# The modulation products and the norm means of a two-part block, moved from VectorE to TensorE

## Chip, core and metric

The kernel runs on one core of one Trainium2 chip. The metric is the device time of one execution in microseconds. It was 3975.23 us before the change, the median of three runs (3972.05 to 3977.29).

## What is computed

A sequence of 512 positions and 1024 features passes through two layers of a first block (hybrid mixer, cross attention over a memory of 256 positions, convolved feed-forward; each followed by a layer norm), then through a second block that is steered by a condition vector. Cut to what matters here:

```python
for l in range(DEPTH):                       # DEPTH = 2
    h = hybrid_mixer(x, ...)
    x = layer_norm(ALPHA * x + h, ln1_g[l], ln1_b[l])
    h = memory_cross_attention(x, mem, x_wq[l], x_wkv[l], x_wo[l])
    x = layer_norm(ALPHA * x + h, ln2_g[l], ln2_b[l])
    h = conv_ffn(x, f_w_up[l], f_conv_k[l], f_conv_b[l], f_w_down[l])
    x = layer_norm(ALPHA * x + h, ln3_g[l], ln3_b[l])
```

The second block needs, for each of its two layers and two places, the product of silu(c) (1024 values) with a 1024 x 3072 matrix of `mod_w_2`: 12 pieces of 1024 results in all, kept as columns in the tile `modulations`. They depend on nothing that the first block computes.

## The kernel before

Activations are kept transposed: the tile `x_t` holds features on 128 partitions in 8 tiles of 512 positions. A weight product is split for accuracy: activations into a high and a low part, and each weight tile by GpSimd into `w_high` and `w_low` (lines L200 and L202). A *unit* (the function `unit`) is one tile of 128 outputs: for each of its K blocks of 128 inputs three matmuls of 512 columns (L215 to L217), so 24 for K = 8. The results go in turn to two banks of the PSUM tile `gemm`. A *pair* (`unit_pair`, L252 to L254) interleaves the first two units of a stage.

Raw weights come from memory through the ring `w_raw` of four slots. SyncE issues the loads in the order of the program; each waits until the load four places before it has been read (`raw_free`). A split tile has a ring of two, so GpSimd begins on a tile when the unit two before is done.

In `conv_ffn` the modulation work rides along. The function `extra` is called after each of the first 48 units of a layer: 24 up units, 8 down units of K = 8, 16 up units. Each call loads one 128 x 1024 tile of `mod_w_2` in the same ring and has it consumed by `mod_unit`: VectorE multiplies it by one value of silu(c) per partition and adds it to the two banks of the PSUM tile `outs` (L420, L423). After eight such tiles ScalarE copies the sum to `work` (L432), and at the next call `mod_out` has TensorE sum over the partitions with eight matmuls of one column each, and VectorE copies eight columns out (L446). Between these steps the up units' results go through the convolution and gate: ScalarE L500, VectorE L505 and L508 for each half, then VectorE's product L525, ScalarE's high part L531 and VectorE's low part L535. `extra` stands ahead of the convolution of its own unit in each engine's program. The down units of K = 4 that follow the 48th call are 12 matmuls long.

In each of the three layer norms of a layer, the mean over features is made from the eight tiles as they appear: VectorE adds each finished tile to a running sum (`mean_part`, L586), and one float32 matmul with a constant matrix makes the mean. `mean_part` is called after each of the eight output units of `w_mix_out` (24 matmuls each), `x_wo` (12) and the last part of `f_w_down` (30).

All engines run the same Python program and wait for each other by counting semaphores. Every operation written through the helper `mm` has the line L296 in the profile.

## Time and profile before

| | before |
|---|---|
| median of 3 runs | 3975.23 us |
| profiled execution, device time | 3972.05 us |
| its span | 3970.2 us |
| granted TensorE clock, mean | 0.954 of full |
| TensorE matmuls busy | 3627.1 us (91%) |
| TensorE weight loads busy | 2804.4 us (71%) |
| VectorE busy | 1697.9 us (43%) |
| ScalarE busy | 1013.3 us (26%) |
| GpSimd busy | 1861.6 us (47%) |

The span is the profiled stretch; the device time adds 1.85 us around it. Matmuls are pipelined and a busy time counts their overlap once, while the duration of a single one holds its passage through the array. So the price of a matmul in a stream is read from the distance of starts and not from its duration. PE is TensorE, PEld its weight loads, DVE VectorE, ACT ScalarE, POOL GpSimd, SP SyncE.

### The profile page before, as it was taken

The page shows a single profiled execution, that of the slowest core. Times are in us where ns is not written, and L with a number is a line of the kernel's source. Part 1 is how long each engine was busy: PE and PEld are TensorE (multiplying, and loading weights), DVE is VectorE, ACT ScalarE, POOL GpSimd, SP SyncE. Part 2 cuts the span into 40 slices and gives each one's busy share as a digit, 9 for nine tenths or more (in the row PEclk, how much of TensorE's full clock was granted, in tenths as well). Part 3 has the DMA queues.
Part 4 walks back from the last instruction along what each step waited for, and adds up shares of the span by engine and source line. Part 5 has one row for each costly group of instructions (what it writes and reads, how often), then busy time and mean ns, then how long its engine had stood idle before and what let it go on. Part 6 is the DMA issues. An engine that isn't in the chain of part 4 may idle for free.

```text
span 3970.2 us, 43969 instructions
## 1 busy us (share of the span) xinstructions
PE 3627.1 (91%) x17537; PEld 2804.4 (71%) x17537; DVE 1697.9 (43%) x2437; ACT 1013.3 (26%) x1955; POOL 1861.6 (47%) x1218
## 2 busy tenths in 40 slices
PE   7899987999989998879998799999899989989998
PEld 5677765787766776758776576776688757757886
DVE  3454434756234544246562454233633143225332
ACT  1244213312033342232121454233210023212011
POOL 3334462565633435525555243433466533345664
PEclk8999999999989999999999799999899989989998
DMA  4111231655321222216553122221233322122332
GB/s 125 54 54 54 86 100 48 182 172 162 98 60 55 59 59 83 83 54 185 170 159 86 43 72 59 70 59 52 84 96 91 90 65 63 40 77 74 96 90 69
DMA packets 578690, 345.13 MB, mean 87 GB/s; under 512 B 15935, under 2 KB 561976, under 8 KB 578488
## 3 DMA queue, kind: packets, MB, share of 16 engines
q1 hardware_dynamic: 574541, 337.34, 29.2%
q10 hardware_dynamic: 3947, 4.99, 0.4%
q8 instruction: 140, 2.29, 0.3%
q14 instruction: 62, 0.51, 0.0%
HBM read 340.14 MB, written 2.14 MB: 86 GB/s over the span
## 4 chain that ended last, share of the span: by engine, by line
PE 79%; DVE 8%; ACT 5%; POOL 3%; issue 2%; DMA 2%; SPq 0%; ACTq 0%; POOLq 0%; DVEq 0%
PE gemm L215 21%; PE gemm L216 20%; PE gemm L217 20%; PE outs L296 6%; PE scores L296 5%; POOL w_low L202 2%; PE gemm L252 1%; DMA w_raw<-in_f_w_up 1%; PE scores L1414 1%; PE gemm L253 1%; PE gemm L254 1%; POOL w_high L200 1%; DVE work L1403 1%; ACT tiles L630 1%; DVE tiles L525 1%
## 5 line engine op out<-in xcount | busy, mean ns | idle before, releaser
L200 POOL CAST w_high<-w_raw 128x1024 fp32r<-128x1024 f32 (+3 forms) x585 | 551.0, 942 | 1999.8 <-PE gemm L217 1573.5
L202 POOL TENSOR_TENSOR w_low<-w_raw,w_high 128x1024 fp32r<-128x1024 f32 (+3 forms) x585 | 1236.8, 2114 | 46.8
L215 PE MATMUL gemm<-x_high,w_high 128*128 128x512 f32 x2584 | 1044.7, 404 | 65.6 <-POOL w_low L202 45.9
L216 PE MATMUL gemm<-x_low,w_high 128*128 128x512 f32 x2584 | 1021.8, 395 | 0.0
L217 PE MATMUL gemm<-x_high,w_low 128*128 128x512 f32 x2584 | 1021.1, 395 | 0.0
L215 PEld LDWEIGHTS gemm<-x_high,w_high 128*128 128x128 f32 x2584 | 495.3, 192 | 187.7 <-POOL w_low L202 62.4
L215 PE MATMUL gemm<-split_tiles,w_high 128*128 128x512 f32 (+1 forms) x1456 | 574.1, 394 | 25.1 <-DVE split_tiles L535 9.5
L217 PEld LDWEIGHTS gemm<-x_high,w_low 128*128 128x128 f32 x2584 | 493.6, 191 | 107.9
L216 PEld LDWEIGHTS gemm<-x_low,w_high 128*128 128x128 f32 x2584 | 494.6, 191 | 103.2 <-issue 3.4
L216 PE MATMUL gemm<-split_tiles,w_high 128*128 128x512 f32 (+1 forms) x1456 | 564.4, 388 | 0.0
L217 PE MATMUL gemm<-split_tiles,w_low 128*128 128x512 f32 (+1 forms) x1456 | 563.9, 387 | 0.0
L215 PEld LDWEIGHTS gemm<-split_tiles,w_high 128*128 128x128 f32 x1456 | 276.7, 190 | 97.3 <-issue 12.0
L217 PEld LDWEIGHTS gemm<-split_tiles,w_low 128*128 128x128 f32 x1456 | 275.7, 189 | 61.7
L216 PEld LDWEIGHTS gemm<-split_tiles,w_high 128*128 128x128 f32 x1456 | 276.4, 190 | 58.0 <-issue 0.5
L1713 ACT ACTIVATE work<-gemm 128x512 f32<-128x512 f32 x64 | 38.3, 598 | 499.2 <-PE gemm L217 488.3
L1724 DVE TENSOR_TENSOR split_tiles<-work,split_tiles 128x512 fp32r<-128x512 f32 x64 | 157.7, 2465 | 2.9
L296 PE MATMUL outs<-tiles,mats 128*32 128x128 f32 (+1 forms) x968 | 98.7, 376 | 59.2 <-ACT tiles L602 27.1
L296 PE MATMUL scores<-tiles 64*128 64x512 f32 (+6 forms) x564 | 132.7, 500 | 13.4 <-DVE tiles L1301 5.2
L500 ACT ACTIVATE work<-gemm,layer_params 128x512 f32<-128x512 f32 x88 | 68.1, 776 | 284.1 <-PE gemm L217 276.8
L1755 DVE TENSOR_TENSOR tiles<-tiles,gemm 128x512 f32<-128x512 f32 x48 | 33.0, 687 | 238.4 <-PE gemm L217 238.4
L296 PEld LDWEIGHTS outs<-work,tiles 128*64 128x64 f32 (+1 forms) x1312 | 96.0, 150 | 48.9 <-issue 34.5
L296 PE MATMUL outs<-work,tiles 128*64 128x128 f32 (+4 forms) x1312 | 125.5, 293 | 3.9 <-ACT work L2210 3.9
(344 smaller groups left out, 3680.5 us busy)
## 6 DMA issues: line engine op xcount, KB each, us to landing
w_raw<-in_mod_w SPq DMA_DIRECT2D x96, 512.0 KB, 3.7
w_raw<-in_mlp_w SPq DMA_DIRECT2D x96, 512.0 KB, 4.0
w_raw<-in_w_in SPq DMA_DIRECT2D x88, 512.0 KB, 3.8
w_raw<-in_f_w_up SPq DMA_DIRECT2D x88, 512.0 KB, 5.0
w_raw<-in_e_w_in SPq DMA_DIRECT2D x48, 512.0 KB, 3.9
w_raw<-in_o_w_in SPq DMA_DIRECT2D x30, 512.0 KB, 3.9
w_raw<-in_w_branch SPq DMA_DIRECT2D x48, 256.0 KB, 2.7
w_raw<-in_mlp_w SPq DMA_DIRECT2D x32, 384.0 KB, 3.2
```

The lines of the kernel that those rows point to most:

```text
L200: me.pool.tensor_copy(WH[:, h, 0:n], W32[:, s, 0:n]).then_inc(sem["pool_done"], 1)
L202: me.pool.tensor_tensor(WL[:, h, 0:n], W32[:, s, 0:n], WH[:, h, 0:n].bitcast(F32), ALU.subtract).then_inc(sem["w_split"], 1)
L215: me.pe.matmul(o, wh, hi, start=begin and k == 0, stop=False)
L216: me.pe.matmul(o, wh, lo, start=False, stop=False)
L217: mm = me.pe.matmul(o, wl, hi, start=False, stop=end and k == K - 1)
L252: me.pe.matmul(G[:, bank, :], wh, hi, start=k == 0, stop=False)
L253: me.pe.matmul(G[:, bank, :], wh, lo, start=False, stop=False)
L254: last = me.pe.matmul(G[:, bank, :], wl, hi, start=False, stop=k == K - 1)
L296: return me.eng.matmul(o, l, r, start=start, stop=stop)
L500: me.act.activation(acc, o, ACT.Identity, bias=c["f_conv_b"][:, tile:tile + 1], scale=kc[1]).then_inc(sem["act_step"], 1)
L525: me.dve.tensor_tensor(h, ga, gb, ALU.mult).then_inc(sem["dve_step"], 1)
L1724: me.dve.tensor_tensor(lo, h, hi.bitcast(F32), ALU.subtract).then_inc(sem["dve_step"], 1)
```

## The change

A modulation tile is now consumed by TensorE. Four float32 matmuls take its 1024 columns in quarters of 256. The stationary operand is one column of silu(c), repeated 32 times (the new tile `c_columns`, 128 x 8 x 32, filled once at the start); quarter j goes to output partitions 32j to 32j+31, so each of the 32 rows of a quarter holds the same sum. Eight tiles accumulate in PSUM, and the two banks of `outs` take turns. For a result VectorE copies 256 columns out, TensorE transposes them in two halves, and VectorE picks every 32nd column. ScalarE has no part in it any more. A slot of the ring is freed by TensorE's count `w_read`.

The running sum of a norm's mean is gone: eight float32 matmuls with the constant matrix accumulate in PSUM, that of tile j-1 after unit j, and the last two after the last unit.

```diff
--- before.py
+++ after.py
@@ -136,6 +136,7 @@
         T2 = sb("work", [P, 8, S])
         scale_rows = sb("scales", [P, P])
         MD = sb("modulations", [P, 96])
+        c_wide = sb("c_columns", [P, KD, 32])
         G = ctx.enter_context(nc.psum_tensor("gemm", [P, 2, S], F32))
         Q = ctx.enter_context(nc.psum_tensor("scores", [P, 4, S], F32))
         O = ctx.enter_context(nc.psum_tensor("outs", [P, 2, S], F32))
@@ -407,43 +408,38 @@
         def mod_unit(me, l, i, free):
 
             which, piece, k = i // 24, i % 24 // KD, i % KD
-            acc = O[:].rearrange("p t n -> p (t n)")
+            half = (i // KD) % 2
             s_, landed = fetch(me, a["mod_w_2"][l, which][k * P:(k + 1) * P, piece * D:(piece + 1) * D]
                                .rearrange("p (k n) -> p k n", n=P), KD * P, P)
-            read = me.tick("dve_step")
-            me.raw_free[s_] = ("dve_step", read)
-            if me.dve:
-                me.dve.wait_ge(w_landed[s_], landed)
+            read = me.tick("w_read")
+            me.raw_free[s_] = ("w_read", read)
+            if me.pe:
+                me.pe.wait_ge(w_landed[s_], landed)
                 if k == 0:
-                    me.dve.wait_ge(sem["dve_step"], free)
-                    me.dve.wait_ge(sem["act_step"], me.mod_kept if i else me.c_ready)
-                    me.dve.tensor_scalar(acc, W32[:, s_, :], c_act[:, 0:1], None, ALU.mult).then_inc(sem["dve_step"], 1)
-                else:
-                    me.dve.wait_ge(sem["dve_step"], me.mod_last)
-                    me.dve.scalar_tensor_tensor(acc, W32[:, s_, :], c_act[:, k:k + 1], acc, ALU.mult,
-                                                ALU.add).then_inc(sem["dve_step"], 1)
-            me.mod_last = read
-            if k == KD - 1:
-                me.mod_kept = me.tick("act_step")
-                if me.act:
-                    me.act.wait_ge(sem["dve_step"], read)
-                    if i >= KD:
-                        me.act.wait_ge(sem["pe_step"], me.mod_summed)
-                    me.act.activation(T2[:, 4:6, :], O[:], ACT.Copy).then_inc(sem["act_step"], 1)
+                    me.pe.wait_ge(sem["dve_step"], free)
+                for j in range(4):
+                    last = mm(me, O[32 * j:32 * j + 32, half, 0:256], c_wide[:, k, :],
+                              W32[:, s_, 256 * j:256 * j + 256], k == 0, k == KD - 1)
+                last.then_inc(sem["w_read"], 1)
             return read
 
         def mod_out(me, l, i, read):
 
-            n = 48 * l + 8 * (i // KD)
-            me.mod_summed, made = me.tick("pe_step"), me.tick("dve_step")
+            half, n = (i // KD) % 2, 48 * l + 8 * (i // KD)
+            kept, turned, made = me.tick("dve_step"), me.tick("pe_step"), me.tick("dve_step")
+            if me.dve:
+                me.dve.wait_ge(sem["w_read"], read)
+                me.dve.tensor_copy(T[:, 2, 0:256], O[:, half, 0:256]).then_inc(sem["dve_step"], 1)
             if me.pe:
-                me.pe.wait_ge(sem["act_step"], me.mod_kept)
-                for t in range(8):
-                    last = mm(me, Q[:, 0, t:t + 1], T2[:, 4 + t // 4, t % 4 * P:t % 4 * P + P], M["ones"][:, 0:1])
+                me.pe.wait_ge(sem["dve_step"], kept)
+                for h in range(2):
+                    last = me.pe.transpose(Q[:, 0, h * P:(h + 1) * P], T[:, 2, h * P:(h + 1) * P], M["ident"])
                 last.then_inc(sem["pe_step"], 1)
             if me.dve:
-                me.dve.wait_ge(sem["pe_step"], me.mod_summed)
-                me.dve.tensor_copy(MD[:, n:n + 8], Q[:, 0, 0:8]).then_inc(sem["dve_step"], 1)
+                me.dve.wait_ge(sem["pe_step"], turned)
+                me.dve.tensor_copy(MD[:, n:n + 8].rearrange("p (j h) -> p h j", h=2),
+                                   Q[:, 0, 0:256].rearrange("p (h c) -> p h c", h=2)[:, :, 0:P:32]
+                                   ).then_inc(sem["dve_step"], 1)
             return made
 
         def ring(k):
@@ -578,18 +574,15 @@
 
         def mean_part(me, j, added):
 
-            total = T[:, 13, :]
-            if j > 0:
-                summed = me.tick("dve_step")
-                if me.dve:
-                    me.dve.wait_ge(sem["dve_step"], added)
-                    me.dve.tensor_tensor(total if j == KD - 1 else O[:, 0, :], X[:, 0, :] if j == 1 else O[:, 0, :],
-                                         X[:, j, :], ALU.add).then_inc(sem["dve_step"], 1)
+            if me.pe and j >= 1:
+                me.pe.wait_ge(sem["dve_step"], me.mean_next)
+                mm(me, O[:, 0, :], M["mean"], X[:, j - 1, :], j == 1, False)
+            me.mean_next = added
             if j == KD - 1:
                 me.mean_made = me.tick("pe_step")
                 if me.pe:
-                    me.pe.wait_ge(sem["dve_step"], summed)
-                    mm(me, O[:, 0, :], M["mean"], total).then_inc(sem["pe_step"], 1)
+                    me.pe.wait_ge(sem["dve_step"], added)
+                    mm(me, O[:, 0, :], M["mean"], X[:, j, :], False, True).then_inc(sem["pe_step"], 1)
 
         def square_part(me, j, tile, ready):
 
@@ -2957,10 +2950,14 @@
                 marked[k] = high
             low_part(KD - 1)
             layer_columns(me, 0)
-            me.c_ready = me.tick("act_step")
+            silu, wide = me.tick("act_step"), me.tick("dve_step")
             if me.act:
                 me.act.wait_ge(sem["c_landed"], 32)
                 me.act.activation(c_act, c_act, ACT.Silu).then_inc(sem["act_step"], 1)
+            if me.dve:
+                me.dve.wait_ge(sem["c_landed"], 32)
+                me.dve.wait_ge(sem["act_step"], silu)
+                me.dve.tensor_copy(c_wide[:], c_act.unsqueeze(2).broadcast_to([P, KD, 32])).then_inc(sem["dve_step"], 1)
             if True:
                 for l in range(DEPTH):
                     first_layer(me, l)
```

TensorE's queue at the first modulation result, layer 0, before. `gemm` lines are a unit's matmuls; `scores<-mats,work` is the sum over partitions:

```order
L216 MATMUL gemm<-x_low,w_high 128x512
L217 MATMUL gemm<-x_high,w_low 128x512
L296 MATMUL scores<-mats,work 128x1 x8
L215 MATMUL gemm<-x_high,w_high 128x512
L216 MATMUL gemm<-x_low,w_high 128x512
```

The same place now; `c_columns` is the stationary operand of a modulation tile:

```order
L217 MATMUL gemm<-x_low,w_high 128x512
L218 MATMUL gemm<-x_high,w_low 128x512
L436 MATMUL scores<-mats,tiles 128x128 x2
L297 MATMUL outs<-w_raw,c_columns 32x256 x4
L216 MATMUL gemm<-x_high,w_high 128x512
L217 MATMUL gemm<-x_low,w_high 128x512
```

Two transposes stand for the eight one-column matmuls, and behind every unit of the 48 stand four matmuls of 256 columns. Behind the opening pair stand eight in a row.

VectorE's queue at the same result, before, from the convolution of the unit before last on:

```order
L505 SCALAR_TENSOR_TENSOR work<-gemm,layer_params,work 128x511
L508 SCALAR_TENSOR_TENSOR work<-gemm,layer_params,work 128x511
L423 SCALAR_TENSOR_TENSOR outs<-w_raw,params,outs 128x1024
L505 SCALAR_TENSOR_TENSOR work<-gemm,layer_params,work 128x511
L508 SCALAR_TENSOR_TENSOR work<-gemm,layer_params,work 128x511
L525 TENSOR_TENSOR tiles<-work 128x512
L535 TENSOR_TENSOR split_tiles<-tiles,split_tiles 128x512
L446 COPY modulations<-scores 128x8
L420 TENSOR_SCALAR outs<-w_raw,params 128x1024
L505 SCALAR_TENSOR_TENSOR work<-gemm,layer_params,work 128x511
```

And now:

```order
L501 SCALAR_TENSOR_TENSOR work<-gemm,layer_params,work 128x511
L504 SCALAR_TENSOR_TENSOR work<-gemm,layer_params,work 128x511
L501 SCALAR_TENSOR_TENSOR work<-gemm,layer_params,work 128x511
L504 SCALAR_TENSOR_TENSOR work<-gemm,layer_params,work 128x511
L521 TENSOR_TENSOR tiles<-work 128x512
L531 TENSOR_TENSOR split_tiles<-tiles,split_tiles 128x512
L432 COPY tiles<-outs 128x256
L440 COPY modulations<-scores 128x2x4
L501 SCALAR_TENSOR_TENSOR work<-gemm,layer_params,work 128x511
L504 SCALAR_TENSOR_TENSOR work<-gemm,layer_params,work 128x511
```

The instructions over 1024 columns (L420, L423) are gone, and a copy of 256 columns (L432), for which TensorE's transposes wait, stands behind the gate product and the low part of the tile before (L525 and L535 before, L521 and L531 now).

TensorE's queue at the end of `w_mix_out`, layer 0, before; `mats` is the constant matrix:

```order
L215 MATMUL gemm<-x_high,w_high 128x512
L216 MATMUL gemm<-x_low,w_high 128x512
L217 MATMUL gemm<-x_high,w_low 128x512
L296 MATMUL outs<-tiles,mats 128x512
L215 MATMUL gemm<-split_tiles,w_high 128x256
```

And now:

```order
L216 MATMUL gemm<-x_high,w_high 128x512
L217 MATMUL gemm<-x_low,w_high 128x512
L218 MATMUL gemm<-x_high,w_low 128x512
L297 MATMUL outs<-x_t,mats 128x512 x2
L216 MATMUL gemm<-split_tiles,w_high 128x256
```

Two matmuls with `x_t` stand there for the one with the sum, and one more stands behind each of the six units before.

## Rows read from the trace of the kernel before

**Rows 1.** The page's chain that ended last: share of the span by engine.

```profile
PE 79%; DVE 8%; ACT 5%; POOL 3%; issue 2%; DMA 2%; SPq 0%; ACTq 0%; POOLq 0%; DVEq 0%
```

**Rows 2.** Table of stages: us of each engine, granted clock, DMA share, GB/s.

```profile
core 0: us, PE busy (x) PEld busy (x) DVE busy (x) ACT busy (x) POOL busy (x), PEclk, DMA share, GB/s
700.00:1090.00 390.00, 375.56 (x1655) 306.20 (x1653) 206.25 (x218) 66.25 (x96) 234.02 (x151) 0.98 0.52 156
1780.00:2170.00 390.00, 372.33 (x1643) 302.54 (x1642) 208.39 (x228) 69.13 (x99) 229.12 (x149) 0.99 0.51 150
707.00:713.00 6.00, 5.68 (x18) 4.50 (x19) 5.16 (x6) 0.77 (x2) 3.62 (x3) 0.72 0.84 232
819.00:825.00 6.00, 5.80 (x25) 4.80 (x26) 2.79 (x4) 0.00 (x0) 3.53 (x3) 1.00 0.83 257
```

**Rows 3.** Line of time, TensorE, first modulation result: start us, us, what, idle before.

```profile
746.95 0.40 PE L217 MATMUL gemm<-x_high,w_low 128*128 128x512 f32 x1
747.19 1.84 PE L296 MATMUL scores<-mats,work 128*128 128x1 f32 x16
...
749.21 0.40 PE L216 MATMUL gemm<-x_low,w_high 128*128 128x512 f32 x1
```

**Rows 4.** Line of time, GpSimd, three casts of up weights in the first convolution stage.

```profile
720.28 1.04 POOL L200 CAST w_high<-w_raw 128x1024 fp32r<-128x1024 f32 x1 [1.92 <-PE gemm L217]
725.72 1.04 POOL L200 CAST w_high<-w_raw 128x1024 fp32r<-128x1024 f32 x1 [1.92 <-PE gemm L217]
...
815.35 1.04 POOL L200 CAST w_high<-w_raw 128x1024 fp32r<-128x1024 f32 x1 [5.09 <-DMA w_raw<-in_f_w_up]
```

**Rows 5.** Line of time, VectorE and TensorE, end of the first convolution stage.

```profile
1089.53 0.69 DVE L564 SCALAR_TENSOR_TENSOR x_t<-x_t,gemm 128x512 f32<-128x512 f32 x1 [5.57 <-PE gemm L217]
1090.26 0.69 DVE L586 TENSOR_TENSOR tiles<-outs,x_t 128x512 f32<-128x512 f32 x1
1091.00 1.12 PE L296 MATMUL outs<-tiles,mats 128*128 128x512 f32 x2 [1.50 <-DVE tiles L586]
```

**Rows 6.** Line of time, VectorE, around the first modulation result.

```profile
740.74 1.28 DVE L423 SCALAR_TENSOR_TENSOR outs<-w_raw,params,outs 128x1024 f32<-128x1024 f32 x1
...
747.27 2.07 DVE L535 TENSOR_TENSOR split_tiles<-tiles,split_tiles 128x512 fp32r<-128x512 f32 x1 [0.70 <-ACT split_tiles L531]
```

**Rows 7.** Line of time, TensorE: one group of four 32-column matmuls, then two groups.

```profile
3123.34 0.39 PE L217 MATMUL gemm<-split_tiles,w_low 128*128 128x512 f32 x1
3123.66 0.43 PE L296 MATMUL outs<-tiles,mats 128*32 128x128 f32 x8
...
3124.35 0.39 PE L216 MATMUL gemm<-split_tiles,w_high 128*128 128x512 f32 x1
...
3456.90 0.39 PE L217 MATMUL gemm<-x_high,w_low 128*128 128x512 f32 x1
3457.22 0.65 PE L296 MATMUL scores<-tiles,mats 128*32 128x128 f32 x16
...
3458.14 0.40 PE L216 MATMUL gemm<-x_low,w_high 128*128 128x512 f32 x1
```

**Rows 8.** Line of time, TensorE: two waits in the first convolution stage.

```profile
707.32 0.50 PE L215 MATMUL gemm<-x_high,w_high 128*128 128x512 f32 x1 [2.98 <-DVE outs L423]
...
819.20 0.50 PE L215 MATMUL gemm<-x_high,w_high 128*128 128x512 f32 x1 [1.67 <-POOL w_low L202]
```

**Rows 9.** Line of time, TensorE: four transposes of 128 columns.

```profile
76.22 0.60 PE L1208 MATMUL scores<-mats,tiles 128*128 128x128 f32 x4
```

**Rows 10.** TensorE's waits in the first, then the second convolution stage: us, times, longest.

```profile
PE gemm L215 <- POOL w_low L202: 6.0, 4, 1.9
...
PE gemm L215 <- POOL w_low L202: 7.5, 6, 2.6
...
PE gemm L215 <- DVE work L508: 2.4, 1, 2.4
```

**Rows 11.** Line of time, TensorE: five float32 matmuls of 512 columns in a row.

```profile
82.14 4.45 PE L296 MATMUL outs<-work,mats 128*128 128x512 f32 x10
...
86.67 0.40 PE L216 MATMUL gemm<-x_low,w_high 128*128 128x512 f32 x1
```

## The prediction

> **What bounds the kernel now.** I read the chain that ended last first. TensorE's matmuls are 79% of it and VectorE's work 8% [rows 1]: what is added to TensorE's queue is paid unless it falls into a wait, and what is taken off VectorE pays only where TensorE was waiting for it. The change touches two kinds of place, so I then read those. The modulation units run in the two convolution stages (about 700 to 1090 us and 1780 to 2170 us). The table of stages shows TensorE busy for 375.6 and 372.3 of 390 us there at a granted clock of 0.98 and 0.99 of 2.4 GHz, VectorE for 206 and 208 us [rows 2]. The line of time shows split-product matmuls 0.23 us apart, with no gap between them [rows 3]. GpSimd begins on each weight tile when a unit ends: 720.28 and 725.72, so a unit of 24 matmuls takes 5.44 us, 0.227 each, and of that GpSimd idles 1.92 [rows 4]. VectorE's share fits as well. These stages are TensorE's, with 14.4 and 17.7 us of gaps. The mean parts follow output-projection units of 12, 24 or 30 matmuls in three norms of each of the two first layers, and there too TensorE runs without a gap until the last addition [rows 5].
>
> The sum is made against the profiled execution, 3972.05 us (span 3970.2 and 1.85 around it). The median of the runs is 3975.23, 3.2 more, and I carry the difference over.
>
> **Part 1, the 96 modulation units, onto TensorE.** Each loses one VectorE instruction over 1024 columns, 1.28 us [rows 6], and TensorE gets four plain float32 matmuls of 256 columns, each with 32 stationary columns and its own 32 output partitions. The nearest rows are the same form with 128 columns, in the sums of squares. (The records show each float32 matmul twice, so x8 is four.) One group of four lies between a matmul at 3123.34 and the second after it at 3124.35: 1.01 us where two spacings would be 0.454, so the group costs 0.556. Two groups in a row cost 3458.14 − 3456.90 − 0.454 = 0.786 [rows 7]. The second group adds 0.23 us, while four 128-column matmuls one after another would need 4 × 0.215 = 0.86 (from 0.86 us for 512 columns, below). So the four run side by side, and about 0.34 us of the first is entering and leaving. A 256-column group should cost 0.556 + 0.215 = 0.77 us, and 96 × 0.77 = **+73.9 us**. Bounds: 0.556 if the width costs nothing (53.4), 1.11 if everything in the narrow group grows with the width (106.6), 4 × 0.43 = 1.72 if nothing overlaps (165.1). I take 0.77, since the pair of narrow groups, with the same columns and twice the weight loads, measured 0.786.
>
> The four matmuls side by side are the point where a page can be weighed. The Trainium skill ("TensorE: Matmul & The Clock Gate", Measured speedup vs the span model) gives 3.07 times for four row tiles and 2.38 for three column tiles; as an estimate by the first figure, four of 0.43 would take 0.56 us and the sum would be 20 us lower. The narrow group of this trace reaches only 0.86 / 0.556 = 1.5 times, and I go by it.
>
> **Where these matmuls are hidden.** In each stage the first two weight tiles are multiplied as a pair, and TensorE then stands 2.98 us until 707.32 [rows 8], 3.37 from the last matmul's start, because GpSimd can prepare the third only when the first is used up. The first two modulation units now stand in that gap: 4 × 0.77 = **−3.1 us** over both stages. After that gap the granted clock is 0.72 over 6 us, while it stays at 1.00 after the 1.67 us gap at 819.20 [rows 2, 8]. With two groups inside, the remaining gap is 2.98 − 1.54 = 1.4 us, so I expect no fall: 6 × 0.28 = 1.7, twice, about **−3.6 us** with the following matmuls (this could equally be 0).
>
> **Part 2, the 12 results.** Before, eight one-column matmuls stand between a matmul at 746.95 and the second after them at 749.21: 2.26 − 0.454 = 1.81 us [rows 3], 12 times: **−21.7 us**. In their place stand two 128-column transposes; four of them are 0.60 us busy [rows 9], so two should be half of it with pipelining left out, and at most the whole. I take 0.30, **+3.6 us**. VectorE's two small copies and ScalarE's lost copy are beside the matmuls.
>
> But a wait is added. TensorE used to wait for ScalarE's copy, which is queued ahead of the convolution work. Now it waits for VectorE's copy, which is queued behind the gate product and its low part of the tile before (the order section shows it). Queued behind TensorE's wait are the next units' matmuls, so it is paid. The unit before the one that ends at 747.2 [rows 3] ended 5.44 us earlier, at 741.7, and its low part ends at 749.34 [rows 6], 7.6 us after it. That chain started late, behind ScalarE's modulation copy, and its low part is stretched to 2.07 us. Without the copy and half of the stretch, less some 1.7 us and with 0.3 for the new copy, I put that copy's end at 6.2 us after the unit's. TensorE comes to it 0.77 + 5.44 = 6.2 us after that end, so in ten of twelve cases little is lost. The sixth result of each layer comes after a unit of only 12 matmuls: 0.77 + 12 × 0.23 = 3.5 us, so it waits about 2.5 us, 2 × 2.5 = **+5.0 us**. Bounds: 0, and 2.5 on all twelve (30).
>
> **Part 3, the weight ring.** A ring of four slots holds up and modulation weights in turn, filled by one queue in order. Slots of modulation weights are freed when they were read: before by VectorE, in pairs and late, now by TensorE right after its unit. Late freeing holds the next up weights; GpSimd waits 5.1 us for them and TensorE 1.67 us for GpSimd [rows 4, 8]. In the stages TensorE waits 6.0 and 7.5 us for GpSimd's low parts, and 2.4 us for the convolution behind a backlog on VectorE [rows 10]. Now each up weight tile is asked for a whole unit earlier than GpSimd needs it. Of these 15.9 us I let go all but the wait where small down tiles are followed by large up ones, which the ring does not make, and half of the backlog: **−12 us** (bounds −16 and 0).
>
> **Part 4, the means.** Seven VectorE additions of 0.70 us and one matmul become eight float32 matmuls of 512 columns. Five such in a row stand between 82.14 and 86.67: (4.53 − 0.227) / 5 = 0.86 us each; I use 0.87 with its entry [rows 11]. X0 to X5 are inserted in a gapless stream: 6 × 0.87 = 5.2 us a norm. X6 runs in the wait for the last addition. X7 starts where the removed addition started rather than after it: 1091.00 becomes about 1090.27, −0.73 [rows 5]. Per norm +4.5, for six norms **+26.9 us**. The relief of VectorE itself is worth nothing: it was idle 5.6 us before that addition. The bound from below is 6 × −0.73 if all seven hid; nothing in the stream has such gaps.
>
> The one new VectorE copy at the start is hidden: the first unit's matmuls run beside it.
>
> **Sum:** 73.9 − 3.1 − 3.6 − 21.7 + 3.6 + 5.0 − 12 + 26.9 = +69.0 us. 3975.23 + 69 = **4044 us**, slower by 1.7%.
>
> **Rivals.**
> - The groups overlap less at full width: 1.11 us each, +33 us, about 4077. For it: the narrow group reached only 1.5 times, and two points do not say what the 0.34 us depends on. Against: the second narrow group added only 0.23.
> - No overlap at all: 1.72 us each, 4044 + 91 = 4135. Against it stand both groups of [rows 7].
> - The new wait on VectorE's copy costs 2.5 us in all twelve results: +25, about 4069. For it: the low part ended 7.6 us after its unit in rows 6.
> - The other side: the stage is bound by the weight ring, not by TensorE. Then matmuls added between units fall into waits. Place: every unit of the stages. Price: all 73.9 of part 1 and the gains that presuppose a TensorE bound (−3.1, −3.6) vanish, leaving −21.7 + 3.6 + 5.0 − 12 + 26.9 = +2, 3977 us, no change. It decides from the point where units stand 0.77 us further apart than their matmuls need. For it: GpSimd often waits for weights. Against: the spacing is 24 × 0.227 in most units.
>
> **How the numbers follow.** Forecast 0.73 (with 4024 to 4064 as its own range: the cheap group bound of −20, and the wait and relief bounds), partial overlap 0.10, twelve waits 0.09, no overlap 0.03, ring 0.03, anything else that makes it faster 0.02. 4020 to 4082 holds all but the last cases and the tails. About 0.2% is what a measurement of this kernel can tell from no change; nearly all cases lie above it. Slower 0.95, same 0.03, faster 0.02.
>
> **What would show it.** In the changed profile: a group of four between units at 0.77 us; mean matmuls at 0.87 after units of each norm; waits for w_low gone except the 3.4 us and 0.9 us ones; two transposes where the eight one-column matmuls were; a wait of 2.5 us at the sixth result; units near 6.2 us apart. The prediction is wrong if the group takes over 1 us, if TensorE waits for VectorE's small copy in every result, or if units stay at 5.44 us.

## The result

The changed kernel takes 4037.62 us in the median of five runs (4034.64 to 4049.26), 62.4 us more than the 3975.23 before; the ratio is 1.0166 (95% interval 1.015 to 1.018). 4044 was predicted, in a range of 4020 to 4082. The profiled execution took 4036.18 us, 64.1 more than that of before, with a span of 4034.2.

| | before | after |
|---|---|---|
| TensorE matmuls busy | 3627.1 us | 3708.1 us |
| VectorE busy | 1697.9 us | 1538.4 us |
| ScalarE busy | 1013.3 us | 1003.2 us |
| GpSimd busy | 1861.6 us | 1850.3 us |
| granted TensorE clock, mean | 0.954 | 0.959 |

The page's chain that ended last, share of the span by engine, to be held against [rows 1]:

```profile
PE 83%; DVE 7%; ACT 5%; POOL 2%; issue 2%; ACTq 0%; DMA 0%; SPq 0%; POOLq 0%; DVEq 0%
```

TensorE's share of the chain rose from 79 to 83%. VectorE lost 160 us of work, and the kernel became 62 us slower all the same.

The table of stages of the changed kernel (us of each engine, granted clock, DMA share, GB/s), to [rows 2]; the last two rows are the 6 us behind the opening pair of each convolution stage:

```profile
700.00:1090.00 390.00, 380.70 (x1873) 283.92 (x1872) 136.53 (x171) 64.93 (x96) 210.47 (x136) 0.99 0.51 148
1780.00:2170.00 390.00, 375.31 (x1887) 275.39 (x1885) 154.18 (x201) 79.58 (x118) 203.76 (x131) 0.98 0.50 146
712.00:718.00 6.00, 5.84 (x28) 4.58 (x32) 1.77 (x3) 0.68 (x2) 3.98 (x3) 1.00 0.99 309
1828.00:1834.00 6.00, 6.00 (x32) 4.55 (x32) 1.57 (x3) 0.90 (x2) 4.11 (x3) 1.00 0.70 227
```

VectorE's work in the stages fell from 206 and 208 us to 137 and 154, and TensorE's rose to 380.7 and 375.3 of 390 while the stages themselves grew longer.

Three places of TensorE's line of time in the changed kernel (start us, us, what): a modulation group between two units, the first result, and a mean matmul behind one of the last units.

```profile
742.49 0.39 PE L218 MATMUL gemm<-x_high,w_low 128*128 128x512 f32 x1
742.81 0.64 PE L297 MATMUL outs<-w_raw,c_columns 128*32 128x256 f32 x8
...
743.72 0.39 PE L217 MATMUL gemm<-x_low,w_high 128*128 128x512 f32 x1
...
754.97 0.39 PE L218 MATMUL gemm<-x_high,w_low 128*128 128x512 f32 x1
755.20 0.38 PE L436 MATMUL scores<-mats,tiles 128*128 128x128 f32 x2
755.51 0.64 PE L297 MATMUL outs<-w_raw,c_columns 128*32 128x256 f32 x8
...
1109.62 0.40 PE L218 MATMUL gemm<-split_tiles,w_low 128*128 128x512 f32 x1
1109.85 1.02 PE L297 MATMUL outs<-x_t,mats 128*128 128x512 f32 x2
...
1110.94 0.39 PE L217 MATMUL gemm<-split_tiles,w_high 128*128 128x512 f32 x1
```

By the same reading as in [rows 7] the group costs 743.72 − 742.49 − 0.454 = 0.776 us; over the 40 groups of a layer that stand alone between two units the mean is 0.77. This reading ends at the second matmul behind the group, and the next few stand up to 0.01 us further apart than before. From one unit to the next it is 5.44 us before and 6.24 now, so the full price of a group is 0.80 us. The transposes cost 0.22 us: the group behind them starts 0.54 us after the last unit matmul instead of 0.32. The mean matmul costs 1110.94 − 1109.62 − 0.46 = 0.86 us.

Since both kernels issue the same 12,648 records of unit matmuls in the same order, the start of each can be subtracted from that of its twin. This table is worked out from the two lines of time; the last column says what lies between a row and the one above it:

| place (start before, us) | changed kernel later by, us | what lies in between |
|---|---|---|
| first unit matmul, 30.14 | +0.84 | |
| last part of the first mixer, 511.07 | −4.10 | nothing changed |
| behind the first norm's mean, 562.76 | +0.64 | norm 1: +4.74 |
| opening pair, 691.6 | +3.89 | −1.5, then norm 2: +4.76 |
| third up unit, 707.32 | +4.84 | pair and gap: +0.95 |
| last four up units of the stage, 1003.85 | +23.55 | the 46 other modulation tiles: +18.7 |
| last down unit, 1086.54 | +28.36 | six of norm 3's matmuls: +4.8 |
| layer 1, third up unit, 1786.05 | +41.91 | two norms +9.6, pair, others |
| layer 1, 2089.20 | +58.75 | modulation tiles: +16.8 |
| second block, 2230.13 to the end | +63.9 | norm 6: +5.2; from here on nothing changed |

The whole loss is made in the first block: 35.5 us in the two stages and about 28 us in the six norms. The rest nearly cancels: −4.1 us before the first norm, +2.2 at the two opening pairs, and some +2.5 at places with unchanged code. The second block does not move by 0.1 us here. That is not so in every profile: against the same profile of before, the second block, whose code no experiment changes, is 6.9 us shorter in `mean_only` and 7.9 in `own_ring_early`. A single profile's total can be off by that much, so the readings below go by places.

### The profile page after: what moved, and what is told of

The parts are those of the page before. It is cut to its first block, busy times and chain, and to the rows that moved or that the text cites. A ratio compares the mean times of both kernels' runs of the same rounds, so it can differ in the third digit from the quotient of the medians.

```text
span 4034.2 us, 45107 instructions
## 1 busy us (share of the span) xinstructions
PE 3708.1 (92%) x18221; PEld 2806.8 (70%) x18221; DVE 1538.4 (38%) x2312; ACT 1003.2 (25%) x1943; POOL 1850.3 (46%) x1218
## 4 chain that ended last, share of the span: by engine, by line
PE 83%; DVE 7%; ACT 5%; POOL 2%; issue 2%; ACTq 0%; DMA 0%; SPq 0%; POOLq 0%; DVEq 0%
PE gemm L216 22%; PE gemm L218 21%; PE gemm L217 21%; PE outs L297 8%; PE scores L297 5%; PE gemm L253 1%; POOL w_low L203 1%; PE scores L1407 1%; PE gemm L254 1%; PE gemm L255 1%; DVE work L1396 1%; ACT tiles L623 1%; POOL w_high L201 1%; DVE tiles L1500 0%; DVE tiles L1497 0%
## 5 line engine op out<-in xcount | busy, mean ns | idle before, releaser
L216 PE MATMUL gemm<-split_tiles,w_high 128*128 128x512 f32 (+1 forms) x1456 | 585.9, 402 | 24.5 <-DVE split_tiles L531 9.5
L217 PE MATMUL gemm<-split_tiles,w_high 128*128 128x512 f32 (+1 forms) x1456 | 564.8, 388 | 0.0
L501 DVE SCALAR_TENSOR_TENSOR work<-gemm,layer_params,work 128x511 f32<-128x511 f32 x88 | 65.9, 749 | 270.6 <-ACT work L496 270.6
L297 PE MATMUL outs<-tiles,mats 128*32 128x128 f32 (+1 forms) x956 | 89.9, 359 | 55.8 <-ACT tiles L595 27.1
```

The costliest lines, as they stand in the source:

```text
L216: me.pe.matmul(o, wh, hi, start=begin and k == 0, stop=False)
L217: me.pe.matmul(o, wh, lo, start=False, stop=False)
L297: return me.eng.matmul(o, l, r, start=start, stop=stop)
L501: me.dve.scalar_tensor_tensor(acc[:, 1:S], o[:, 0:S - 1], kc[0], acc[:, 1:S], ALU.mult, ALU.add).then_inc(sem["dve_step"], 1)
```

## The experiments

Each kernel ran on one chip together with runs of the kernel before, whose median was 3970.26 us beside `mean_only`, `mods_only`, `own_ring` and `scalar_copy`, and 3972.99 us beside the other four. Each ratio is to these. The diffs are cut to the lines that matter.

**The means alone.** The function `mean_part` of the changed kernel in the kernel of before:

```diff
-                    me.dve.tensor_tensor(total if j == KD - 1 else O[:, 0, :], X[:, 0, :] if j == 1 else O[:, 0, :],
-                                         X[:, j, :], ALU.add).then_inc(sem["dve_step"], 1)
+                mm(me, O[:, 0, :], M["mean"], X[:, j - 1, :], j == 1, False)
```

> The kernel before with part 4 alone: the means as eight float32 matmuls, the modulation work as it was on VectorE. If the sum of the prediction is right, six inserted matmuls of 0.87 us less 0.73 us at the end of each of six norms: +27 us, about 4002 us. Rival, the added matmuls fall into gaps of the units: under +10 us, about 3985. The changed kernel was 4 us ahead at the first norm, before any changed work; if that belongs to the new copy of silu(c) at the start, this kernel, which has no such copy, is not ahead there; if it is a matter of when the clock is granted, it may or may not be.

It took 4003.08 us (3998.11 to 4012.45), a ratio of 1.008 (1.0064 to 1.0096), so +25 to +38 us, and 33 by the medians. The profiled span is 3996.5, 26.3 more than before. That this is the +26.9 of the sum is chance: in its line of time the kernel is 33.2 us behind at the end of the first block, part of it by a lower clock, and 6.9 us come back in the unchanged second block. What bears the term is each place: the 36 inserted matmuls cost 0.86 us each by the reading above, 31 us, and behind the first norm the next matmul comes 0.73 us sooner. The matmuls are not hidden. This kernel, too, was ahead at the first mixer's end, by 4.80 us, without any copy of silu(c): being ahead there is no part of the change.

**The modulation alone.** The reverse: the changed kernel with `mean_part` of before.

> The changed kernel with the means back on VectorE: the running sum of VectorE and one matmul a norm. By the sum it should be 27 us under the changed kernel, about 4010 us, which leaves parts 1 to 3 at +35 us. If the two parts help or hinder each other, the two parts alone do not add up to the whole change of +62 us within 5 us.

4009.52 us (4001.79 to 4010.92), ratio 1.0089 (1.0073 to 1.0105), +29 to +42 us; the span is 4008.4, 38.2 more. The excesses of the two ratios add to 0.0169, and the whole change has 0.0166. So the parts add up within the 6 us or so that these runs can tell. In the stages alone the line of time shows +41.1 us here and +35.5 in the changed kernel; 4.8 us of the difference are unit matmuls at the wide spacing of the low clock, which the changed kernel does not have there.

**The price of a group.** Two kernels change the four matmuls. The first narrows them, and with them VectorE's copy and what the transposes read; it leaves out half of each result:

```diff
-                    last = mm(me, O[32 * j:32 * j + 32, half, 0:256], c_wide[:, k, :],
-                              W32[:, s_, 256 * j:256 * j + 256], k == 0, k == KD - 1)
+                    last = mm(me, O[32 * j:32 * j + 32, half, 0:128], c_wide[:, k, :],
+                              W32[:, s_, 256 * j:256 * j + 128], k == 0, k == KD - 1)
```

> The changed kernel with only the first 128 of each quarter's 256 columns multiplied (half of each modulation result is left out). If a group's price is its width once plus a fixed part, the group falls from 0.77 to the 0.556 us of the narrow groups of before, and 92 groups outside the opening gaps save 92 x 0.215 = 20 us. If everything in a group grew with the width it would fall to 0.39 us and save 35 us; if width costs nothing, 0.

The second lets all four add into the same 32 partitions, with the start and the end of the accumulation set to match; its results are the quarters added up:

```diff
-                    last = mm(me, O[32 * j:32 * j + 32, half, 0:256], c_wide[:, k, :],
-                              W32[:, s_, 256 * j:256 * j + 256], k == 0, k == KD - 1)
+                    last = mm(me, O[0:32, half, 0:256], c_wide[:, k, :],
+                              W32[:, s_, 256 * j:256 * j + 256], k == 0 and j == 0, k == KD - 1 and j == 3)
```

> The changed kernel with all four matmuls of a group on the same 32 output partitions (the quarters are added up, and three quarters of each modulation result is left out). If the four ran side by side only because they had their own columns of the array, each now takes 256 columns by itself: 4 x 0.43 = 1.72 us and more a group instead of 0.77, about 92 x 0.95 = +87 us over the changed kernel. If they overlapped for another reason (loads hidden, little work each), the time stays at 4037 us.

TensorE's line of time at one group, narrow:

```profile
727.86 0.39 PE L218 MATMUL gemm<-x_high,w_low 128*128 128x512 f32 x1
728.18 0.42 PE L297 MATMUL outs<-w_raw,c_columns 128*32 128x128 f32 x8
...
728.87 0.39 PE L217 MATMUL gemm<-x_low,w_high 128*128 128x512 f32 x1
```

and with all four in one place:

```profile
727.42 0.39 PE L218 MATMUL gemm<-x_high,w_low 128*128 128x512 f32 x1
727.74 1.91 PE L297 MATMUL outs<-w_raw,c_columns 128*32 128x256 f32 x8
729.58 0.50 PE L216 MATMUL gemm<-x_high,w_high 128*128 128x512 f32 x1
729.92 0.40 PE L217 MATMUL gemm<-x_low,w_high 128*128 128x512 f32 x1
```

The narrow group costs 728.87 − 727.86 − 0.454 = 0.556 us, the very figure of [rows 7]. The kernel takes 4021.92 us in two runs, ratio 1.0123 (1.0104 to 1.0141), 16 less than the changed one, where 20 were expected; from unit to unit it is 6.03 us instead of 6.24, so the groups give 92 × 0.21 = 20 us, and what takes 4 of them back is not at the groups.

The group in one place costs 729.92 − 727.42 − 0.454 = 2.05 us, and the kernel takes 4153.44 us, ratio 1.0454 (1.0435 to 1.0473), 116 more than the changed one, where 87 were expected. The expectation took 4 × 0.43 = 1.72 us for a group. The width was right: in the trace the eight records of a group (two for each matmul) start 0.216 us apart, so each matmul takes 0.43. What was left out is the 0.34 us for entering and leaving the narrow form, which the prediction had itself worked out from [rows 7]: 1.72 + 0.34 = 2.06. With 2.05 for 0.77 the 92 groups give 117 us. The mean over 40 groups is 0.77, 0.56 and 2.05 us in the three kernels, and all three are 0.34 us and the width: 0.43, 0.21 and 1.72.

So side by side the four take the time of one, and in one place that of four. Here the four also add into the same addresses. That this alone makes them slow is ruled out by their spacing, which is that of the plain width (0.86 us for 512 columns in [rows 11]), and by the 24 matmuls of a unit, which add into one bank 0.227 us apart.

**The wait at the result.** In the changed kernel TensorE waits at four of the twelve results for VectorE's copy. TensorE's line of time at these four, then VectorE's at the first of them:

```profile
1006.46 0.44 PE L436 MATMUL scores<-mats,tiles 128*128 128x128 f32 x2 [1.68 <-DVE tiles L432]
...
1871.94 0.44 PE L436 MATMUL scores<-mats,tiles 128*128 128x128 f32 x2 [0.80 <-DVE tiles L432]
...
1923.50 0.44 PE L436 MATMUL scores<-mats,tiles 128*128 128x128 f32 x2 [0.84 <-DVE tiles L432]
...
2125.78 0.44 PE L436 MATMUL scores<-mats,tiles 128*128 128x128 f32 x2 [1.97 <-DVE tiles L432]
...
```

```profile
1003.76 0.69 DVE L521 TENSOR_TENSOR tiles<-work 128x512 f32<-128x512 f32 x1
1005.21 0.86 DVE L531 TENSOR_TENSOR split_tiles<-tiles,split_tiles 128x512 fp32r<-128x512 f32 x1 [0.76 <-ACT split_tiles L527]
1006.00 0.41 DVE L432 COPY tiles<-outs 128x256 f32<-128x256 f32 x1
```

The copy L432 stands behind the gate product L521 and the low part L531, as the order showed. 1.68 and 1.97 us fall on the sixth result of each layer and 0.80 and 0.84 on the first two of layer 1: 5.3 us in all, where 5.0 were put on the sixth alone. Why the first two results of layer 1 wait and those of layer 0 do not is open. The experiment moves the copy:

```diff
-                me.dve.wait_ge(sem["w_read"], read)
-                me.dve.tensor_copy(T[:, 2, 0:256], O[:, half, 0:256]).then_inc(sem["dve_step"], 1)
+                    me.act.wait_ge(sem["w_read"], read)
+                    me.act.activation(T[:, 2, 0:256], O[:, half, 0:256], ACT.Copy).then_inc(sem["act_step"], 1)
```

(in `mod_unit` after the eighth tile, ahead of the convolution of the same unit).

> The changed kernel, with the copy of 256 columns out of PSUM made by ScalarE ahead of the convolution of the same unit instead of by VectorE behind the tile before. If TensorE's waits at the results come from the place in VectorE's queue, about 4.5 us go: 4033 us. Rival: ScalarE's copy delays the convolution and the banks of PSUM, then it is not faster than 4037 us.

It is not faster: 4039.21 us (4037.09 to 4045.02), ratio 1.0172 (1.0156 to 1.0189) against 1.0166. The four waits are gone, but two others appear. TensorE's line of time, two units after the sixth result of each layer:

```profile
1010.23 0.47 PE L216 MATMUL gemm<-split_tiles,w_high 128*128 128x512 f32 x1 [0.69 <-DVE x_t L565]
...
2128.61 0.47 PE L216 MATMUL gemm<-split_tiles,w_high 128*128 128x512 f32 x1 [1.69 <-DVE x_t L565]
```

and VectorE's there:

```profile
1007.79 1.62 DVE L536 TENSOR_TENSOR split_tiles<-tiles,split_tiles 128x512 fp32r<-128x512 f32 x1 [0.76 <-ACT split_tiles L532]
...
1009.41 1.27 DVE L565 SCALAR_TENSOR_TENSOR x_t<-x_t,gemm 128x512 f32<-128x512 f32 x2
```

The down units of K = 4 are 2.8 us long. The third of them needs the PSUM bank that VectorE's addition to `x_t` (L565) frees, and that addition stands behind the same low part (L536, 1.62 us here). TensorE waits 0.69 and 1.69 us for it: 2.4 of the 5.3 us come back as a new wait. In the line of time the two stages are 3.2 us shorter than in the changed kernel, and 5 us are lost again at places that the edit does not touch. A gain of 3 us is below what these runs can tell. Taking the chain off VectorE, or a longer unit there, might save more; neither was tried.

**The weight ring.** The relief of the ring was a gain inside a loss. The next kernel takes it alone, from the kernel of before: modulation tiles go into four slots of their own (in SBUF tiles that are free in this stage), VectorE's work stays.

```diff
-            s_, landed = fetch(me, a["mod_w_2"][l, which][k * P:(k + 1) * P, piece * D:(piece + 1) * D]
-                               .rearrange("p (k n) -> p k n", n=P), KD * P, P)
+            s_, landed = i % 4, 16 * (12 * l + i // 4 + 1)
+            slot = T[:, (9, 11, 16, 18)[s_]:(9, 11, 16, 18)[s_] + 2, :]
+            if me.sp:
+                me.sp.wait_ge(sem["dve_step"], me.mod_reads[i - 4] if i >= 4 else me.mod_start)
+                me.sp.dma_start(slot, ...).then_inc(m_landed[s_], 16)
```

> The kernel before, VectorE's modulation work unchanged, but the modulation tiles get four slots of their own in tiles of the SBUF that are free in the convolution stage, so the up and down weights have the ring of four to themselves. If TensorE's waits for the low parts in these stages came from late freed ring slots, all of them but two of 0.9 us go, 14 to 16 us: about 3960 us, faster than the kernel before, with no work put on TensorE. Rival: GpSimd or the transfers themselves are late, then the waits stay and the time stays at 3975 us.

3955.69 us (3950.69 to 3961.29), ratio 0.996 (0.9945 to 0.9974): 14.6 us less than the kernel before, close to the 15 expected, but not by the path expected. TensorE's waits in its first stage (us in total, times, longest), to be held against the first row of [rows 10]:

```profile
PE gemm L216 <- POOL w_low L203: 7.5, 2, 6.6
```

Of the four waits within the stage (6.0 us) only 0.9 is left, but the gap behind the pair has grown from 2.98 to 6.59 us. SyncE's queue and GpSimd's line of time show why:

```profile
700.57 0.82 SPq L416 DMA_DIRECT2D tiles<-in_mod_w  x2
701.43 0.43 SPq L185 DMA_DIRECT2D w_raw<-in_f_w_up  x1
```

```profile
707.61 1.04 POOL L201 CAST w_high<-w_raw 128x1024 fp32r<-128x1024 f32 x1 [26.48 <-DMA w_raw<-in_f_w_up]
```

The load of the third up tile was issued at 701.43, behind the first modulation tile's wait for the end of the norm; in the kernel before it was issued at 677.59 and was in memory long since. The next kernel moves only that wait:

```diff
-                me.sp.wait_ge(sem["dve_step"], me.mod_reads[i - 4] if i >= 4 else me.mod_start)
+                if i >= 4:
+                    me.sp.wait_ge(sem["dve_step"], me.mod_reads[i - 4])
+                else:
+                    me.sp.wait_ge(sem["pe_step"], me.squares_summed)
```

> own_ring with one wait moved: the first four loads of modulation tiles wait for the sums of squares of the norm before and not for the end of that norm. In own_ring the gap behind the opening pair grew by 3.6 us in each layer, since the load of the third up tile stood in SyncE's queue behind the wait of the first modulation tile. If that is the cause, both go: another 7 us, about 22 us under the kernel before. If GpSimd is what is late, the gap stays at 6.6 us.

3947.83 us (3947.57 to 3952.46), ratio 0.9939 (0.9927 to 0.9952), 25 us under the kernel before, where 22 were expected. Its waits in the same stretch:

```profile
PE gemm L216 <- DVE outs L433: 3.0, 1, 3.0
PE gemm L216 <- POOL w_low L203: 0.9, 1, 0.9
```

The gap is 2.98 us again and 0.9 us stays, so the ring and its queue made 5.1 of the first layer's 6.0 us and 9.0 of the second's 9.9, the 2.4 us behind VectorE's backlog among them. VectorE's work is the same here, so it was the late loads and not the amount of its work. In the line of time the two stages are 19.3 us shorter: the 14.1 of these waits, shorter ones (some units behind a result stood 5.6 to 5.7 us apart and are at 5.44 now) and a different clock. Outside the two stages the profiled run loses 5 us in the first block and gains 7.9 in the second, at places that were not changed.

**A version that beats both.** From what the runs showed: work for TensorE is cheap only in TensorE's own waits or side by side. So the accumulation stays on VectorE, with its own ring; the sum over partitions uses four 32-column matmuls side by side, and the transposes come a call later, when ScalarE's copy is long done; the mean of a norm adds seven tiles on VectorE and multiplies them in the wait for the eighth.

```diff
+                for j in range(4):
+                    last = mm(me, Q[32 * j:32 * j + 32, 0, 0:256], M["ones"][:, 0:32],
+                              T2[:, 4 + j // 2, j % 2 * 256:j % 2 * 256 + 256])
...
+                    me.pe.wait_ge(sem["dve_step"], me.mean_summed)
+                    mm(me, O[:, 0, :], M["mean"], total, True, False)
+                    me.pe.wait_ge(sem["dve_step"], added)
+                    mm(me, O[:, 0, :], M["mean"], X[:, j, :], False, True).then_inc(sem["pe_step"], 1)
```

> The kernel before with own_ring_early and two small edits. The mean: seven tiles are summed on VectorE and multiplied in the wait for the last one, whose own matmul is added behind: 0.7 us a norm, 4 us. The result: the sum over partitions by four 32-column matmuls side by side and two transposes a call later, 0.77 + 0.22 us for 1.81: 0.8 x 12 = 10 us. With own_ring_early 36 us under the kernel before, ratio about 0.991. Rival: the second PSUM copy and the later transposes bring waits of their own, then it stands at own_ring_early.

3933.96 us (3927.31 to 3940.42), ratio 0.9898 (0.9883 to 0.9914): 39 us under the kernel before, where 36 were expected, and 104 under the changed kernel. Each result costs 0.81 us less (12 × 0.81 = 10 us), and behind four of the six norms the next matmul comes 0.72 us sooner. Its sum of a result, TensorE's line of time:

```profile
740.13 0.39 PE L218 MATMUL gemm<-x_high,w_low 128*128 128x512 f32 x1
740.45 0.64 PE L297 MATMUL scores<-work,mats 128*32 128x256 f32 x8
...
741.35 0.39 PE L217 MATMUL gemm<-x_low,w_high 128*128 128x512 f32 x1
```

741.35 − 740.13 − 0.454 = 0.77 us, and 0.23 for the transposes a call later, for the 1.81 of [rows 3].

## Why the prediction was right, and where a step was not

**What bounds the kernel.** Right. The 160 us taken from VectorE paid only at the ring, which `own_ring_early` relieves with VectorE's work unchanged, and at the end of norms, by 0.7 us. Work put on TensorE was paid at every place outside its waits. The sum of +69 us came out at +62.4, with errors in several terms.

**Part 1.** 0.77 us a group was predicted and 0.77 measured by the same reading (0.80 from unit to unit), and `one_place` and `narrow` show both halves of the working: side by side, and the width once over a fixed part. The rival without overlap was priced too low, at 1.72 us for 2.05, as it left out that fixed part. By the 3.07 times that the Trainium skill gives for four row tiles of 512 columns ("TensorE: Matmul & The Clock Gate", Measured speedup vs the span model) a group would, as an estimate, have taken 0.56 us. Here the ratio of the group in one place to the group side by side is 2.05 / 0.77 = 2.7, and the trace decides.

**The opening gap.** The first two groups of each stage are hidden in it. TensorE's line of time:

```profile
709.11 1.07 PE L297 MATMUL outs<-w_raw,c_columns 128*32 128x256 f32 x16
712.16 0.50 PE L216 MATMUL gemm<-x_high,w_high 128*128 128x512 f32 x1 [1.98 <-POOL w_low L203]
```

The two groups stand in the gap, which still ends when GpSimd is ready, 3.37 us after the start of the last pair matmul (708.79) as before. So they cost nothing.

**The clock, −3.6 us.** This step had the right sign and a wrong reason. I took the fall to 0.72 behind the gap [rows 2] for a consequence of an empty gap. In the changed kernel the clock is 1.00 there, as predicted. But the modulation alone has the same groups in the same gap, and its table of stages shows:

```profile
704.60:710.60 6.00, 5.97 (x19) 4.75 (x20) 2.49 (x3) 0.63 (x1) 3.74 (x2) 0.72 1.00 309
1803.80:1809.80 6.00, 6.00 (x19) 4.78 (x20) 2.42 (x3) 0.63 (x1) 3.73 (x2) 0.72 0.71 225
```

It is 0.72 again, while `best`, with an empty gap, has 1.00:

```profile
702.12:708.12 6.00, 6.00 (x26) 4.97 (x27) 5.16 (x5) 0.84 (x2) 3.43 (x3) 1.00 1.05 368
```

The changed kernel had a lower clock in the 12 us of the pair itself instead, 0.77 and 0.75 where the kernel before and the modulation alone have 0.86. Its row for the pair of layer 0:

```profile
695.49:707.49 12.00, 12.00 (x42) 9.69 (x43) 8.53 (x13) 8.49 (x14) 0.00 (x0) 0.77 0.00 1
```

So in these kernels the low clock lies a little earlier or later against the work, and what is won behind the gap is in part lost ahead of it. It is not always a trade: in layer 1 `mean_only`, with an empty gap, is low in the pair and behind the gap:

```profile
1797.23:1809.23 12.00, 11.99 (x40) 9.66 (x41) 9.82 (x14) 8.49 (x14) 0.00 (x0) 0.75 0.03 7
1814.22:1820.22 6.00, 6.00 (x14) 4.74 (x15) 5.16 (x5) 0.63 (x1) 3.30 (x2) 0.50 0.61 182
```

At the low clock (1.2 GHz and not 2.4) unit matmuls stand 0.43 us apart and not 0.23. Counted by that, the low clock cost 1.4 and 1.6 us behind the two gaps before and nothing in the changed kernel, whose two pairs became 0.95 and 1.3 us longer. At the place of the prediction this is worth 0.8 us and not 3.6. Another 2.8 us of low clock further on in the two stages went as well, which brings the sum to −3.6 by chance. What sets the moment is open.

**Part 2.** The one-column matmuls were worth 21.7 us as said, the transposes cost 0.22 and not 0.30 (2.7 us for 3.6). The wait came to 5.3 for 5.0, but that is in part luck: the sixth results waited 1.68 and 1.97 us and not 2.5, and two others made up for it.

**Part 3, the ring, −12 us.** Mis-sized. TensorE's waits in the first stage (the second stage has the same row):

```profile
PE gemm L216 <- POOL w_low L203: 2.9, 2, 2.0
```

2.0 of each 2.9 is the opening gap. 0.9 is left, so 15.9 − 1.8 = 14.1 us went, the whole of the backlog on VectorE with it, where I had kept half. The sum had +42 us for parts 1 to 3, and the stages measured +35.5. These 2.1 us, the 2.2 more that low clock gave back within the stages, the 0.9 of the transposes and short waits that went with the ring are most of the difference. The 0.03 us that each group cost above 0.77 goes against it.

**Part 4.** Inserted matmuls cost 0.86 us as said, and the end of this norm came 0.72 us sooner: from the last unit matmul to the first subtraction 1119.80 − 1117.47 = 2.33 us, which was 3.05. TensorE's and VectorE's lines of time there:

```profile
1117.47 0.40 PE L218 MATMUL gemm<-split_tiles,w_low 128*128 128x512 f32 x1
1117.70 2.07 PE L297 MATMUL outs<-x_t,mats 128*128 128x512 f32 x4
```

```profile
1117.90 0.69 DVE L560 SCALAR_TENSOR_TENSOR x_t<-x_t,gemm 128x512 f32<-128x512 f32 x1 [7.16 <-PE gemm L218]
1119.80 1.29 DVE L617 TENSOR_TENSOR x_t<-x_t,outs 128x512 f32<-128x512 f32 x2 [1.22 <-PE outs L297]
```

X6's matmul and X7's run without a gap. In the second norm of each layer the next matmul came only 0.18 and 0.25 us sooner, and the six norms together cost some 28 us in the line of time for the 26.9 of the sum.

**The new copy at the start.** I called it hidden beside the first unit. It is not beside it but ahead of it. VectorE's line of time, then TensorE's:

```profile
30.55 0.29 DVE L2960 COPY c_columns<-params 128x256 f32<-128x256 f32 x1 [0.57 <-ACT params L2956]
30.76 0.17 DVE L1107 TENSOR_SCALAR stats<-layer_params 128x8 f32<-128x8 f32 x1
```

```profile
30.98 0.79 PE L253 MATMUL gemm<-x_high,w_high 128*128 128x512 f32 x1 [4.89 <-DVE stats L1107]
```

The first unit matmul waits for VectorE's L1107, which stands behind the copy, and the copy waits for ScalarE's silu. The unit starts at 30.98 instead of 30.14. TensorE's wait ahead of it grew from 4.22 to 4.89 us, so the copy costs 0.67 of the 0.84; the rest is there before it. This was then covered by the clock. The granted clock in one of the first stretches, before:

```profile
48.00:54.00 6.00, 6.00 (x16) 4.63 (x16) 0.00 (x0) 0.00 (x0) 2.45 (x2) 0.55 0.60 176
```

and after:

```profile
48.00:54.00 6.00, 6.00 (x28) 4.97 (x27) 0.00 (x0) 0.60 (x1) 3.44 (x3) 1.00 0.61 178
```

From 48 to 54 us it is 0.55 before and 1.00 after. The changed kernel is 4 us ahead at 511 us by this and similar stretches, and so is the kernel with the means alone, which has no copy. `own_ring` and `own_ring_early` are level with the kernel before there, and `best`, which has no copy either, is 4.7 us ahead.

## What to carry to other kernels

Where one engine runs without gaps, moving work onto it costs its full price even if the engine that gave it up had twice the work (here 160 us against 81); read the price from the distance of starts of the same form in a steady stream. Small float32 matmuls should stand side by side on their own output partitions, and best in a wait that is there anyway. If a shared ring of buffers is freed late by a slow consumer, give that consumer its own slots before moving its work, and look which load stands behind the new wait in the issuing queue.

## What was not expected of the hardware

- Four float32 matmuls with 32 stationary columns and 256 moving ones take 0.77 us on four groups of output partitions and 2.05 us on one. Both are some 0.34 us for entering and leaving this form, between matmuls with 128 stationary columns, and 0.43 us for each width that does not overlap; with 128 moving columns it is 0.56 us, 0.34 and 0.21.
- The granted clock over the 6 us behind the same 3.37 us without unit matmuls was 0.72 or 1.00, each with the gap filled in one kernel and empty in another; in layer 1 of `mean_only` and `own_ring_early`, with an empty gap, it was 0.50.
- Behind a float32 group the next few unit matmuls stand up to 0.01 us further apart than in an undisturbed stream (0.231 to 0.236 us for 0.227).
- Runs of one kernel differ with the clock: the changed kernel's run at a mean clock of 0.954 took 4049.26 us and one at 0.960 took 4034.64.
